# Gated attention on one core: the first stage computes only its diagonal

**Profiler page.** One profiled execution on the slowest core, in us unless ns is written; L12 is line 12 of the kernel. 1 busy time (PEld: TensorE's weight loads), 2 busy tenths in 40 slices (PEclk: granted clock), 3 DMA queues, 4 the chain that ended last, 5 costly groups with the idle time before them and its releaser, 6 DMA issues.

```text
span 2191.9 us, 36906 instructions
## 1 busy us (share of the span) xinstructions
PE 2134.3 (97%) x14122; PEld 1909.8 (87%) x14122; DVE 1608.7 (73%) x2567; ACT 1168.5 (53%) x1862; POOL 102.0 (5%) x93
## 2 busy tenths in 40 slices
PE   9999989999999999999999998999999999999998
PEld 7888969888888899798888998988888999988887
DVE  6668866766886675667667787776877787777877
ACT  5445556544454456565444487535444487545444
POOL 0000000000400000000000102200000002100000
PEclk9999999999999999999999999999999999999999
DMA  7554424555655554344554443224555443224553
GB/s 281 188 187 168 171 96 154 177 204 203 212 196 192 191 188 158 121 163 160 190 191 173 155 154 109 85 77 145 188 189 190 154 154 103 91 78 164 192 189 137
DMA packets 51850, 357.21 MB, mean 163 GB/s; under 512 B 6032, under 2 KB 6672, under 8 KB 10256
## 3 DMA queue, kind: packets, MB, share of 16 engines
q1 hardware_dynamic: 47360, 342.54, 43.9%
q0 software_dynamic: 3088, 10.71, 1.5%
q10 hardware_dynamic: 1280, 2.24, 0.3%
HBM read 354.42 MB, written 1.05 MB: 162 GB/s over the span
## 4 chain that ended last, share of the span: by engine, by line
PE 83%; DVE 8%; ACT 6%; DMA 2%; issue 2%; DVEq 0%; SPq 0%; ACTq 0%
PE tile L907 21%; PE acc L973 13%; PE tile L910 11%; PE acc L976 6%; PE tile L892 5%; PE tile L926 3%; PE tile L895 3%; DVE ring_lo L2173 2%; PE acc L892 2%; DMA ring<-weights 2%; ACT w_hi L1621 2%; PE acc L959 1%; PE tile L931 1%; PE tile L1303 1%; PE tile L1141 1%
## 5 line engine op out<-in xcount | busy, mean ns | idle before, releaser
L2173 DVE TENSOR_TENSOR ring_lo<-ring,w_hi 128x1024 fp32r<-128x1024 f32 x648 | 786.0, 1234 | 404.9 <-ACT w_hi L1621 401.6
L1621 ACT ACTIVATE w_hi<-ring 128x1024 fp32r<-128x1024 f32 x648 | 658.0, 1055 | 684.4 <-DMA ring<-weights 501.8
L907 PE MATMUL tile<-xT_parts,w_hi 128*128 128x512 f32 x2064 | 515.3, 392 | 0.0
L907 PEld LDWEIGHTS tile<-xT_parts,w_hi 128*128 128x128 f32 x2064 | 374.6, 189 | 69.3
L910 PEld LDWEIGHTS tile<-xT_parts,ring_lo 128*128 128x128 f32 x2064 | 281.6, 190 | 20.1
L910 PE MATMUL tile<-xT_parts,ring_lo 128*128 128x256 f32 x2064 | 287.8, 282 | 0.0
L973 PE MATMUL acc<-w_hi,hidden_lo 128*128 128x512 f32 x480 | 187.6, 391 | 0.0
L973 PE MATMUL acc<-w_hi,hidden_hi 128*128 128x512 f32 x480 | 187.4, 390 | 0.0
L892 PE MATMUL tile<-xT_parts,w_hi 128*128 128x256 f32 x1040 | 138.8, 287 | 0.0
L892 PEld LDWEIGHTS tile<-xT_parts,w_hi 128*128 128x128 f32 x1040 | 130.3, 193 | 1.0 <-issue 0.8
L976 PE MATMUL acc<-ring_lo,hidden_hi 128*128 128x512 f32 x480 | 128.3, 389 | 0.0
(11 more groups left out here) (371 smaller groups left out, 3186.0 us busy)
## 6 DMA issues: line engine op xcount, KB each, us to landing
ring<-weights SPq DMA_DIRECT2D x324, 1024.0 KB, 4.8
work<-ln_g_rows POOLq DMA_DIRECT2D x8, 512.0 KB, 5.1
work<-ln_b_rows POOLq DMA_DIRECT2D x8, 512.0 KB, 6.0
work<-rpb POOLq DMA_DIRECT2D x8, 219.0 KB, 6.0
x<-x_in SPq DMA_DIRECT2D x1, 1024.0 KB, 5.5
work<-mem_in ACTq DMA_DIRECT2D x1, 1024.0 KB, 6.6
out<-x SPq DMA_DIRECT2D x2, 512.0 KB, 2.6
const<-consts SPq DMA_DIRECT2D x1, 672.0 KB, 14.1
```

The source lines that it names most:

```text
L907: mm(ps[:, :], high[:, k, :], xT_parts[:, :, k, :], start=(k == 0), stop=False)
L1621: A(high_of(u, h), half_of(ring, u, h), ACT.Copy).then_inc(sems["w_hi"], 1)
L2173: V.tensor_tensor(half_of(ring_lo, u, h), half_of(ring, u, h), high_of(u, h).bitcast(F32), ALU.subtract).then_inc(sems["w_lo"], 1)
```

**Old kernel.**

| | us |
|---|---|
| time, median of 3 runs | 2196.31 (2193.26 to 2199.18) |
| the profiled execution, its own time | 2193.73 |
| its span in the profile | 2191.9 |
| TensorE (PE) busy | 2134.3, 97% |
| VectorE (DVE) busy | 1608.7, 73% |
| ScalarE (ACT) busy | 1168.5, 53% |
| GpSimd (POOL) busy | 102.0, 5% |

**Reference program.**

```python
def step(state, inp):
    q_n, k_n, i_n, b_n = inp
    dec = jnp.exp(jnp.where(incl, b_n[:, :, :, None, :] - b_n[:, :, None, :, :], -jnp.inf))
    att = jnp.einsum('bhtd,bhsd,bhtsd->bhts', q_n, k_n, dec)
    o = (jnp.einsum('bhtd,bhdv->bhtv', q_n * jnp.exp(b_n), state)
         + jnp.einsum('bhts,bhsv->bhtv', att, i_n))
...
for d, fr in enumerate((hf_fwd, hf_bwd)):
    logf = jax.nn.log_sigmoid(fr) + jnp.log1p(lb[d] * jnp.exp(-fr))
    kk = (1.0 - lb[d]) * jax.nn.sigmoid(-fr)
...
o_hg = (o_hf + o_hb).transpose(0, 2, 1, 3)
```

**Modification.** Stage 0 makes only what the diagonal needs. GpSimd multiplies keys by queries elementwise, in place, one instruction of 128x1024 for each direction, behind the preparation of the near block. TensorE then sums over the features with products against one column of ones: 16 products, whose eight result columns all lie in one bank. VectorE copies the eight columns and spreads them over the diagonal blocks by a product with the identity (two of 128x512 elements), which takes the place of ScalarE's two copies. The list of five banks begins with bank 1 instead of bank 0; since stage 0 now takes one bank instead of two, all tiles behind it lie in the banks in which they lay before.

```diff
-FOUR, FIVE, EIGHT = (0, 1, 2, 3), (0, 1, 2, 3, 7), tuple(range(8))
+FOUR, FIVE, EIGHT = (0, 1, 2, 3), (1, 2, 3, 7, 0), tuple(range(8))
@@ plan
-                self.from_chip(("level", l, k), 2)
+                self.from_chip(("level", l, k), 2 if k else 1)
@@ TensorE
                 def level(k):
-                    pe.wait_ge(sems["hg_exp"], (LEVELS + 2) * l + k + 1)
                     if k == 0:
-                        pe.wait_ge(sems["hg_qs"], l + 1)
+                        pe.wait_ge(sems["hg_own"], 2 * l + 2)
+                        ps = open_tile(T[("level", l, k)])
                         for c in range(2):
-                            ps = open_tile(T[("level", l, k)] + c)
                             for h in range(4):
                                 at = slice(h * S + c * P, h * S + (c + 1) * P)
                                 for d in range(2):
-                                    i = mm(ps[:, hd(h)], hKQ[:, 1, d, at], qs_both[:, 1 - d, at], start=(d == 0), stop=(d == 1))
-                            i.then_inc(sems["tile_ready"], 1)
+                                    i = mm(ps[:, 4 * c + h:4 * c + h + 1], hKQ[:, 1, d, at], table("ones")[:, 0:1],
+                                           start=(d == 0), stop=(d == 1))
+                        i.then_inc(sems["tile_ready"], 1)
                         return
+                    pe.wait_ge(sems["hg_exp"], (LEVELS + 2) * l + k + 1)
@@ ScalarE
-                    if k in (0, LEVELS + 1):
-                        whole_level(k)
+                    if k == LEVELS + 1:
+                        whole_level()
@@ VectorE
+            def own_keys(l):
+
+                t = plan.tile[("level", l, 0)]
+                dve.wait_ge(*ready(t))
+                step.link(V.tensor_copy(own[:, :], bank[plan.bank[t]][:, 0:8]))
+                for c in range(2):
+                    i = V.tensor_tensor(hatt[:, c, :, c * P:(c + 1) * P], ident.unsqueeze(1).to_broadcast([P, 4, P]),
+                                        own[:, 4 * c:4 * c + 4].unsqueeze(2).to_broadcast([P, 4, P]), ALU.mult)
+                    if c == 0:
+                        step.link(i)
+                i.then_inc(tile_taken[plan.bank[t]], 1)
@@
                 for k in range(LEVELS + 2):
-                    if 0 < k <= LEVELS:
+                    if k == 0:
+                        own_keys(l)
+                    elif k <= LEVELS:
                         gather(l, k)
@@ GpSimd
                 G.tensor_copy(near_x, eye).then_inc(sems["near_eye"], 1)
+                pool.wait_ge(sems["hg_exp"], (LEVELS + 2) * l + 1)
+                for d in range(2):
+                    G.tensor_tensor(hKQ[:, 1, d, :], hKQ[:, 1, d, :], qs_both[:, 1 - d, :], ALU.mult).then_inc(sems["hg_own"], 1)
+
```

More of the change, by code:

```diff
@@ L595, in build @@
         btot_t = sb("btot_t", [P, 4])
+        own = sb("own", [P, 8])
         def region(at, *shape):
@@ L643, in build @@
         names += ["head_in", "ba_hi", "ba_lo", "masks_in", "lb_arg", "lb_exp", "qkv_conv", "qkv_silu", "conv_done", "conv_step", "final_rows", "final_in",
-                  "hg_num", "hg_log", "hg_logf", "hg_qs", "hg_arg", "hg_exp", "hg_q", "hg_ssq", "hg_std", "hg_out",
+                  "hg_num", "hg_log", "hg_logf", "hg_qs", "hg_arg", "hg_exp", "hg_own", "hg_q", "hg_ssq", "hg_std", "hg_out",
                   "l2_sq", "l2_inv", "l2_done",
@@ L1958, in cross_exp, with whole_level @@
                     A(Q4[:, :, 1, :], F4[:, :, 1, :], ACT.Exp).then_inc(sems["hg_exp"], 1)
-                def whole_level(k):
+                def whole_level():
                     for c in range(2):
-                        q = c if k <= LEVELS else 1 - c
-                        take(T[("level", l, k)] + c, hatt[:, c, :, q * P:(q + 1) * P], lambda ps: heads2(ps[:, :]))
+                        take(T[("level", l, LEVELS + 1)] + c, hatt[:, c, :, (1 - c) * P:(2 - c) * P], lambda ps: heads2(ps[:, :]))
                 def level_exp(k):
@@ L2726, in args @@
                 if k > 1:
-                    dve.wait_ge(*ready(plan.tile[("level", l, k - 2)] + 1))
+                    dve.wait_ge(*ready(plan.tile[("level", l, k - 2)] + (1 if k > 2 else 0)))
                 m, n = 1 << (k - 1), 4 * S
@@ L2743, in gather @@
                     dst = hatt[:, c, :, c * P:(c + 1) * P]
-                    dve.wait_ge(*taken(plan.tile[("level", l, k - 1)] + c))
+                    dve.wait_ge(*taken(plan.tile[("level", l, k - 1)] + (c if k > 1 else 0)))
                     mask = hmask[:, (k - 1) * P:k * P].unsqueeze(1).to_broadcast([P, 4, P])
```

**Effect.** About level: a run takes 0.34% more time than it did.

The kernel became slower: 2200.96 us (median of 13 runs, 2200.43 to 2203.79) against 2193.26 us (13 runs, 2191.57 to 2199.18) for the kernel before. The ratio is 1.0034, with a 95% interval of 1.0026 to 1.0041, or 5.7 to 9.0 us.

The account below looks back on a forecast made before the run. Between weight products TensorE was taken as the bound. Per layer, 2.9 us regained against about 1.7 us of new delay left 1.2 us, 2.4 for two: from 2196.3 to 2194.0 us, range 2188.5 to 2199.0.

Parts of the forecast that it names:

- GpSimd's products start at once and obstruct VectorE while TensorE waits for it: At the low parts of weights: two GpSimd products, 2.44 us each, start at about 1292.2; VectorE loses 1.2 to 4.9 us.
- This costs TensorE about 1.7 us a layer: At the low parts, where VectorE has almost no slack: its loss delays TensorE by about 1.7 us a layer.
- Sixteen one-column products take 1.9 us instead of 5.44: First stage on TensorE: 16 products take about 1.9 us, priced from eight four-column decay sums in 0.95; was 5.44.
- TensorE reaches the next stage 5.4 us earlier, and 2.9 of them survive: Behind the first stage: 5.4 us gained with the 1.89 us wait gone; ScalarE's decay chain moves only 2.9 a layer.
- The strongest way to slower: At the low parts: all 4.9 us reach TensorE, 2.9 come back; 2.0 us a layer, 2200.3 us; slower chance 0.07.

**Why the prediction was wrong.**

The forecast was 2194.0 us, no measurable change, with a range of 2188.5 to 2199.0; the median was 2200.96 us, outside it. The main cause is GpSimd's two new products, placed where VectorE makes the low parts of weights that TensorE reads at once. Put into the otherwise unchanged kernel, these products alone cost a ratio of 1.0034 (1.0022 to 1.0046), the same as the whole change; with them moved 20 us later the changed kernel takes the same time as the kernel before (1.0002, 0.9991 to 1.0012), and in its trace TensorE no longer waits for the low parts.

- *GpSimd's products start at once and obstruct VectorE while TensorE waits for it.* Right as a mechanism: they started straight behind the preparation of the near block, and two low parts went from 2.36 to 5.50 us. The Trainium skill, page "SBUF — State Buffer", section "Who interferes with whom", states that a VectorE instruction with two SBUF inputs contends with a GpSimd instruction that reads SBUF, while one with at most one SBUF input, outside the 2-port modes, does not. The trace agrees: the low parts, with both inputs in SBUF, grew by 3.14 us, and VectorE's operations with one input in PSUM took 1.78 us for four beside the products, as without them.
- *This costs TensorE about 1.7 us a layer.* This is the step that failed. It measured 4.6 us in each of the two layers. The term left out what follows a wait: 0.41 and 2.57 us of waiting instead of 0.31 were followed by a stretch at half clock that took another 1.7 us. VectorE itself lost 3.1 us on the two low parts, inside the 1.2 to 4.9 us that had been stated; TensorE, which had almost no slack at this place, had to wait for 2.7 of them instead of the 1.7 forecast.
- *Sixteen one-column products take 1.9 us instead of 5.44.* Wrong, in both numbers. The price came from the sums of the decays, a row of eight passes that was read as eight products. But an fp32 product is recorded as two passes, so that row held four products; 16 products are 32 passes, and they took 3.63 us. And the 5.44 us contained a drop of the clock behind the 1.89 us wait for the bank: with another bank first and products of full width, the same 32 passes took 3.8 us from first to next. One column instead of 128 saved about 0.1 us (3.72 against 3.84 us, in the same two banks). The Trainium skill, page "TensorE: Matmul & The Clock Gate", section "LDWEIGHTS (loading the stationary operand)", gives the columns of the stationary operand divided by 1.2 GHz as the time of its load. For 128 columns that is an estimate of 107 ns a pass; the trace agrees: one pass starts 109 ns behind the other (3.49 us for 32 passes) at one column, and 110 ns at 64 (3.52 us).
- *TensorE reaches the next stage 5.4 us earlier, and 2.9 of them survive.* It gained 3.8 us there, with 1.89 from the bank's wait and the rest mostly from the clock behind it. What survives was right in the first layer, since ScalarE's chain sets it, and so the wrong price of the stage did not reach the time: TensorE's lag behind the kernel before fell from 7.1 us ahead of the stage to 4.2 at the near block (the small blocks of the second recurrence, where TensorE waits for VectorE), by 2.9 us. In the second layer 3.3 us came back.
- *The strongest way to slower ends at 2200.3 us.* This said that all of VectorE's delay reaches TensorE. It was the right mechanism, but the chance of 0.07 was far too small, and that its time lies within 1 us of the measured one is luck: it was 4.0 us on top of the 2196.3 us of three runs, while the change cost 7.7 us on top of 2193.26. Its 2.0 us a layer measured 1.7 and 1.3 within the two layers of the profile, 3.0 us, where the two profiled executions lie 9.2 us apart and the medians 7.7. The rest lies outside the area and has no term in the prediction: the runs of the changed kernel lost on average 18.3 us to the clock (one minus the mean granted clock, times the time), those of the kernel before 14.1 and 15.0 in two groups of runs. The one-column passes may have a part in it. With GpSimd's products moved later, 64 columns instead of one took the ratio to the kernel before from 1.0002 to 0.9984; in the kernel before with another bank first, one column instead of 128 raised it from 0.9988 to 1.0001. The intervals touch or overlap, and in the profile of the changed kernel itself the clock stayed full behind the passes in both layers, so this is supported and not shown. By kernels the parts add up: 7.5 us for GpSimd's products alone, and 0.4 us (-2.0 to 2.6) for the change with these products moved later, where a gain of some 5.7 us inside the layers is met by losses to the clock.

Open remains how much of the loss to the clock belongs to the width and how much to the longer wait in the near block. Where that wait was 3.35 to 3.52 us long, a drop followed in all eight cases on record (in the changed kernel behind 1367 us, after 3.50 us of waiting), also with products of 64 and 128 columns; the kernel before waits 2.84 and 2.85 us there and had the drop in one layer of two. With another bank first and full products the profile has the drop behind this wait in both layers and none at the stage, and the loss over the runs was 13.8 us, no more than before. How the parts divide over many runs is not separated by any run.

**What to carry to other kernels.**

Before work is given to an idle engine, look at what the engine that shares its path does in those microseconds: the same products cost 7.5 us in one place, and 20 us later, where VectorE had slack, TensorE waited for nothing behind them. When a row is taken as the price of an operation, look at the granted clock of its window and count passes instead of products. A matrix product made narrower need not be shorter: one column instead of 128 saved 0.1 of 3.8 us here. And a time saved ahead of a wait can come back as a longer wait, with a drop of the clock behind it.

**What the runs showed of the hardware that was not expected.**

- A wait of 1.8 to 3.5 us on TensorE was often, not always, followed by one stretch of about 3.4 us at the lower clock, 1.7 us lost. Behind the bank's wait it came in both layers of the kernel before (1.89 and 1.92 us) and in neither with GpSimd's products added (1.94 and 1.82 us); behind the near block's wait it came in all eight cases of 3.35 to 3.52 us and in three of six of 2.38 to 2.85 us. The kernel before had seven such stretches and a part of one in 2192 us, 14.0 us by the clock in its profiled execution, 2.0 of them at the end, where TensorE has no work.
- The clock can fall without any wait ahead of it, behind 3.5 us of one-column products on a TensorE that the profile shows as fully busy (granted clock 1.00, then 0.73 and 0.50 at 1814 to 1818 us, in the changed kernel with GpSimd's products moved later). It did so behind two of six such stages.
- 32 fp32 passes with stationary operands of 128x128 lasted 3.49 us with one column and 3.52 us with 64; in two banks instead of one, 3.72 us with one column and 3.84 us with 128.
- Two GpSimd products of 128x1024 lasted 5.72 us beside VectorE's two low parts, which grew by 3.14 us; 20 us later they lasted 4.77 us, and beside them a VectorE operation of 16 columns took 2.31 us.
